# Block-compression products in small pieces between the attention's first 15 steps, and the samples behind the third head group

## The chip, the cores and the metric

One core of one Trainium2 chip. The metric is the device time of one execution in microseconds. TensorE (PE) multiplies, VectorE (DVE) and ScalarE (ACT) do the elementwise work and empty PE's result banks (PSUM, eight banks of 512 fp32 columns), GpSimd (POOL) and SyncE (SP) mainly issue transfers. Each engine works through its own queue in order; the queues meet only at semaphores.

## The reference, cut to what matters

Two layers, each a token mixer and a mixture of experts. The change lies in the mixer, in its third branch (nsa): attention over compressed blocks, over selected blocks and over a sliding window, for a prompt of 512 tokens and for 8 samples of 8 tokens.

```python
def compress_blocks(x, pe, w1, b1, w2):
    n, l, h, d = x.shape
    nc = (l - CMP_LEN) // CMP_STRIDE + 1
    idx = np.arange(nc)[:, None] * CMP_STRIDE + np.arange(CMP_LEN)[None, :]
    blk = x[:, idx] + pe[None, None, :, None, :]
    blk = jnp.swapaxes(blk, 2, 3).reshape(n, nc, h, CMP_LEN * d)
    hid = jax.nn.gelu(blk @ w1 + b1)
    return hid @ w2

def nsa_mixer(q, kv_cmp, kv_sel, kv_win, gate_logits, pos0, pe, w1, b1, w2):
    ...
    kc = compress_blocks(kv_cmp[:, :, 0], pe[0], w1[0], b1[0], w2[0])
    vc = compress_blocks(kv_cmp[:, :, 1], pe[1], w1[1], b1[1], w2[1])
    ...
    p_cmp = masked_softmax(jnp.einsum('nthgd,nchd->nhgtc', qg, kc), cmask)
    o_cmp = jnp.einsum('nhgtc,nchd->nthgd', p_cmp.astype(vc.dtype), vc)
    ...
    o = g[..., 0:1] * o_cmp + g[..., 1:2] * o_sel + g[..., 2:3] * o_win
```

## The kernel before

A layer runs through `front` (input projections, the small mixers, attention), `merge` (gates and branch products) and `experts`; between them stands a barrier of all engines. `front` writes one queue by hand for each engine: a project part, a mix part, an attend part.

**Mix.** PE transposes the projections (L600 to 626), makes the pooling products (L631 to 648), then the gating products, which need the normalised v (L650 to 663), then all 32 products of the block compression in one run (L665 to 676: keys and values, two halves each, 8 products of 324 columns per half, into banks 0 to 3), the pooling projection (L678 to 683), the gate rows and the keys of the blocks (L685 to 693). DVE's part is `mix_vector` (L1079), with the gelu of the compression in `gelu_in` and `gelu_out` (L1135 to 1155).

**Attend.** The work is a list of 40 `units` (L417 to 420), walked in steps by all engines. Most units are a prompt tile t (3, 2, 1, 0: 512 to 128 keys), one of four head groups i, and a branch. "cs" and "cmp" are the compressed scores of all heads; `samples` are six units for the samples. In step n PE makes `scores(n)`, `transposes(n-3)` and `values(n-4)`; ACT makes `copies(n-3)` (transposed probabilities out of PSUM) and `probs(n)` (exponentials); DVE makes `row_max(n)` and `scale(n-1)`. Score products alternate between two pairs of banks, so `scores(n)` waits for the exponentials of two units before. `GROUPS` are four head groups and the samples; their outputs alternate between banks 6 and 7 (L773), and ACT's `output` empties a bank when its group is done. At the end of each head group the compressed branch is added in the same bank (L807 to 813). `PIECES_AT` (L434) are the steps behind the samples' last value product at which ACT and DVE split the merge's first operands, two of weights and four of x, each into a high and a low part.

**Transfers.** SP issues, behind the projections: the compression's weights, 24 stores of new rows and kept states, then the store of the normalised v of the samples (`o_gmlp_s`, L516), whose landing is vn_stored; then, once the compression is done (L518 to 521), 16 loads of selected rows, the window rows and the merge's first weights. In the kernel before, DVE's `cmp_shift` (L1217) and SP wait for vn_stored.

Of the kernel before, what the change touches and what calls it, by code (L numbers as in the profile page):

```python
# [315 lines left out]
def front(k):  # L316
# [23 lines left out]
    u_done, u1_out, x_ready, th_ready, hid_ready = (sem("cmp_u_done"), sem("cmp_u1_out"), sem("cmp_x_ready"),  # L340
                                                    sem("cmp_tanh_ready"), sem("cmp_hid_ready"))
    gr_out, kc_done, kc_out = sem("gate_rows_out"), sem("kc_done"), sem("kc_out")
    vc_done, vc_out = sem("vc_done"), sem("vc_out")
# [6 lines left out]
    o_done, o_out = sem("o_done"), sem("o_out")  # L350

    with ExitStack() as ctx:
# [12 lines left out]
        with ExitStack() as early:  # L365
            def se(name, shape, dt=F32):
                return early.enter_context(sbuf(nc, name, shape, dt))
            XT = se("XT", [128, 2, CS // 2, NKV, UW])
# [5 lines left out]
                     se("cmp_pages_b", [128, NKV, 2, 512])[:, :, :, :]]  # L374
            rt = vn[:, :, :].rearrange("p i c -> p (i c)").rearrange("p (a c) -> p a c", a=4)
            with ExitStack() as rings:
                if l == 0:

                    rings.enter_context(sbuf(nc, "below_z_w", [128, 1500], F32))
                    k.z_ring, k.z_ring_low = two_types(nc, rings, "z_w_ring", [128, RING, 2 * CW])  # L380
                    k.z_ring_high = rings.enter_context(sbuf(nc, "z_w_high_part", [128, HRING, 2 * CW], F32R))
# [5 lines left out]
            u1 = se("u1", [128, 4, UW])  # L387
        dT = k.oT[:, 0:2, :]
        spare = k.oT[:, 4:8, :].rearrange("p a t -> p (a t)")
        bx, bt, hid = (spare[:, n * 4 * NB:(n + 1) * 4 * NB].rearrange("p (n m) -> p n m", n=4) for n in range(3))  # L390
        hrep = spare[:, 12 * NB:12 * NB + NKV * 4 * 32].rearrange("p (h i c) -> p h i c", h=NKV, i=4)
# [19 lines left out]
        CMP_BANKS = [[0, 1], [2, 3]]  # L411
# [23 lines left out]
        assert PIECES_AT[-1] + 1 < NA  # L435
# [27 lines left out]
        def _(sp):  # L463
# [54 lines left out]
            sp.wait_ge(u_done, 2)  # L518
            sp.wait_ge(x_ready, 2)
# [76 lines left out]
        def mix_tensor(pe):  # L596
# [53 lines left out]
            pe.wait_ge(masked, 1)  # L650
            pe.wait_ge(vn_ready, 1)
# [13 lines left out]
            pe.wait_ge(w1_in, 16)  # L665
            pe.wait_ge(pages_sorted, 5)
            pe.wait_ge(t_out, 10)
# [18 lines left out]
            for g in range(2):  # L686
                pe.matmul(ps[:, 7, 24 * g:24 * g + 24], c["gsel"][0:NS, g * 128:(g + 1) * 128],
                          k.gates[0:NS, NT, :], start=True, stop=True)
            pe.wait_ge(hid_ready, 1)
            for h in range(NKV):  # L690
                last = pe.matmul(ps[h * HD:(h + 1) * HD, 7, 256:256 + NB], k.s["w2"][:, 0:64], hid[:, h, :],
                                 start=True, stop=True)
            last.then_inc(kc_done, 1)

        def attend_tensor(pe):
            def scores(n):
# [5 lines left out]
                if m < 2:  # L702

                    pe.wait_ge(x_ready, m + 1)
# [63 lines left out]
            def values(n):  # L768
# [4 lines left out]
                bank = 6 + gr % 2  # L773
                first = n == first_of[gr]
                if first and gr == 0:

                    pe.wait_ge(vc_out, 1)
                elif first and gr == 1:
                    pe.wait_ge(gr_out, 1)
                elif first:  # L780
                    pe.wait_ge(o_out, gr - 1)
# [25 lines left out]
                if n == last_of[gr]:  # L807
                    if kind == "kv":
# [6 lines left out]
            def cmp_scores(bank):  # L815

                pe.wait_ge(kc_out, 1)
# [11 lines left out]
            def cmp_values():  # L829

                pe.wait_ge(hid_ready, 3)
                pe.wait_ge(y_out, 1)
                for h in range(NKV):
                    pe.matmul(ps[:, 6, h * HD:(h + 1) * HD], hrep[:, h, :, :].rearrange("p i c -> p (i c)"),
                              k.s["w2"][:, 64:128], start=True, stop=True)
                    last = pe.matmul(ps[:, 6, 128 + h * HD:192 + h * HD], hid[:, 2 + h, 32:NB], k.s["w2"][:, 64:128],
                                     start=True, stop=True)
                last.then_inc(vc_done, 1)
# [12 lines left out]
        def _(pe):  # L851
            project_tensor(pe)
            mix_tensor(pe)
            attend_tensor(pe)
# [59 lines left out]
        def mix_scalar(act):  # L914
# [20 lines left out]
            for kv in range(2):  # L935
                pair = slice(2 * kv, 2 * kv + 2)
                act.wait_ge(u_done, kv + 1)
# [1465 lines left out]
```

## Time and profile before

| | us |
|---|---|
| median of 3 runs (lowest, highest) | 1554.57 (1552.34, 1555.91) |
| the profiled execution: its span | 1557.7 |
| layer 1, from the end of the pooling products to the end of attention | 131.48 to 266.66 |
| layer 2, the same | 904.75 to 1043.86 |

The profile gives no other time of its execution than the span; it lies 3.1 us above the median of the runs. Times in the rows are microseconds from the span's start. The granted clock is a share of full speed, 2.4 GHz; the lower of TensorE's two levels, 1.2 GHz, is 0.50, and a value between them is a stretch that saw both.

### The profile page before, as it was taken

The numbers are of one execution on the slowest core, as the hardware profiler recorded it, in microseconds if no ns is written. First come the engines' busy times: TensorE is split into PE (matmuls) and PEld (weight loads), VectorE is DVE, ScalarE is ACT, GpSimd is POOL, SyncE is SP. The second block draws the span as 40 slices with busy tenths as digits, with TensorE's granted clock in tenths as the row PEclk, the third lists the DMA queues.
The fourth block names the chain that finished last, engine by engine and source line by source line (L and its number), as shares of the span: only waits on it lengthen the run. The fifth ranks groups of instructions, "written<-read, shape, count | busy, mean of one in ns | idle before, by whom it ended". The sixth has DMA issues, their size and how long they took to land. (4 is left out here: it accounts for less than half of the span.)

```text
span 1557.7 us, 23011 instructions
## 1 busy us (share of the span) xinstructions
PE 1435.5 (92%) x9168; PEld 1169.0 (75%) x9168; DVE 801.4 (51%) x1351; ACT 612.7 (39%) x1156; POOL 173.0 (11%) x152
## 2 busy tenths in 40 slices
PE   7999899999999969989499999999999999699886
PEld 6897566999997747656378966669999977476553
DVE  3224767433334777566542266664333346775566
ACT  3322568322221236555224325773222212366550
POOL 3011000000000112223012210000000001123221
PEclk9999999999999879999699997999999998799998
DMA  8234401222223659997324143012222246599963
GB/s 277 77 123 158 142 2 33 85 84 92 72 78 149 250 207 347 353 312 236 105 85 142 55 171 129 1 47 83 72 92 77 74 167 227 211 343 354 310 206 129
DMA packets 55861, 239.75 MB, mean 154 GB/s; under 512 B 11718, under 2 KB 19796, under 8 KB 45964
## 3 DMA queue, kind: packets, MB, share of 16 engines
q1 hardware_dynamic: 44716, 216.08, 38.7%
q0 software_dynamic: 11040, 22.21, 6.1%
q8 instruction: 73, 1.20, 0.3%
q14 instruction: 32, 0.26, 0.1%
HBM read 224.55 MB, written 34.49 MB: 166 GB/s over the span
## 5 line engine op out<-in xcount | busy, mean ns | idle before, releaser
L1435 PE MATMUL ps<-xT_high,w_high 128*128 128x288 f32 x704 | 208.0, 295 | 0.0
L1436 PE MATMUL ps<-xT_low,w_high 128*128 128x288 f32 x704 | 207.2, 294 | 0.0
L1437 PE MATMUL ps<-xT_high,w_ring_low 128*128 128x288 f32 x704 | 206.3, 293 | 0.0
L1533 ACT ACTIVATE tanh_gate<-ps 128x576 f32<-128x576 f32 x48 | 31.3, 652 | 295.0 <-PE ps L1437 295.0
L1437 PEld LDWEIGHTS ps<-xT_high,w_ring_low 128*128 128x128 f32 x704 | 132.6, 188 | 0.0
L1436 PEld LDWEIGHTS ps<-xT_low,w_high 128*128 128x128 f32 x704 | 132.5, 188 | 0.0
L1435 PEld LDWEIGHTS ps<-xT_high,w_high 128*128 128x128 f32 x704 | 132.1, 188 | 0.0
L1852 PE MATMUL ps<-down,hidT 128*128 128x512 f32 x256 | 117.3, 601 | 4.4 <-ACT hidT L1903 2.4
L1327 POOL TENSOR_TENSOR ln_rs<-ln_mv,const 128x1 f32<-128x1 f32 (+1 forms) x20 | 17.5, 874 | 879.7 <-DVE ln_mv L1322 879.7
L1585 DVE SCALAR_TENSOR_TENSOR branch_part<-tanh_gate,ps 128x576 f32<-128x576 f32 x32 | 24.1, 754 | 175.7 <-ACT tanh_gate L1533 175.7
L557 PE MATMUL ps<-z_w_high_part,oT_low 128*128 128x454 f32 x260 | 96.8, 372 | 8.5 <-DVE z_w_ring_low L1041 8.5
L2048 DVE TENSOR_TENSOR gate_up_low<-gate_up,oT_low 128x1024 fp32r<-128x1024 f32 x66 | 76.5, 1220 | 54.0 <-ACT oT_low L1890 54.0
L1835 PE MATMUL ps<-gate_up_low,rowsT_high 128*128 128x512 f32 x256 | 102.4, 400 | 0.0
L1041 DVE TENSOR_TENSOR z_w_ring_low<-z_w_ring,z_w_high_part 128x908 fp32r<-128x908 f32 (+1 forms) x34 | 34.1, 1006 | 122.7 <-ACT z_w_high_part L871 122.5
L558 PE MATMUL ps<-z_w_ring_low,oT_low 128*128 128x454 f32 x260 | 96.3, 371 | 0.0
L559 PE MATMUL ps<-z_w_high_part,xT_low 128*128 128x454 f32 x260 | 96.2, 370 | 0.0
L2048 DVE TENSOR_TENSOR gate_up_low<-gate_up,xT_low 128x1024 fp32r<-128x1024 f32 x64 | 74.1, 1218 | 42.6 <-ACT xT_low L1890 42.4
L1560 DVE TENSOR_TENSOR w_ring_low<-w_ring,w_high 128x1280 fp32r<-128x1280 f32 (+2 forms) x52 | 79.7, 1533 | 21.2 <-ACT w_high L1517 19.7
L1852 PEld LDWEIGHTS ps<-down,hidT 128*128 128x128 f32 x256 | 46.8, 193 | 52.5 <-issue 52.4
L963 ACT ACTIVATE probs<-ps,row_max 128x128 f32<-128x128 f32 (+4 forms) x152 | 78.6, 531 | 17.0 <-DVE row_max L1182 16.8
L1182 DVE TENSOR_REDUCE row_max<-ps 128x2 f32<-128x1024 f32 (+3 forms) x76 | 60.7, 800 | 44.6 <-PE ps L723 33.2
L980 ACT COPY probsT<-ps 128x128 f32<-128x128 f32 (+3 forms) x152 | 57.2, 426 | 44.1 <-PE ps L763 38.5
(368 smaller groups left out, 3333.4 us busy)
## 6 DMA issues: line engine op xcount, KB each, us to landing
gate_up<-in_we SPq DMA_DIRECT2D x34, 2048.0 KB, 12.6
down<-in_we SPq DMA_DIRECT2D x32, 1024.0 KB, 10.4
w_ring<-in_wm SPq DMA_DIRECT2D x28, 640.0 KB, 4.1
z_w_ring<-in_wtm SPq DMA_DIRECT2D x30, 454.0 KB, 4.1
w_ring<-in_wm SPq DMA_DIRECT2D x16, 768.0 KB, 4.5
w<-in_w SPq DMA_DIRECT2D x2, 2048.0 KB, 9.4
sel_pages<-in_sel_pages SPq DMA_DIRECT2D x32, 128.0 KB, 2.0
win_rows<-in_win_rows SPq DMA_DIRECT2D x2, 2048.0 KB, 7.9
```

The lines of the kernel that those rows point to most:

```text
L557: pe.matmul(out, w[0], x[0], start=first, stop=False)
L558: pe.matmul(out, w[0], x[1], start=False, stop=False)
L559: return pe.matmul(out, w[1], x[0], start=False, stop=last)
L963: act.activation(P[:, m % 3, h, 0:w], ps[:, bank + h, 0:w], ACT.Exp, bias=mx[:, m % 3, h:h + 1], accum_out=den[:, m % 3, h:h + 1]).then_in ...
L1182: dve.tensor_reduce(mx[:, m % 3, :], ps[:, bank:bank + 2, 0:w], AX.X, ALU.max, negate=True).then_inc(max_ready, 1)
L1435: pe.matmul(out, w[0], x[0], start=first, stop=False)
L1436: pe.matmul(out, w[0], x[1], start=False, stop=False)
L1437: return pe.matmul(out, w[1], x[0], start=False, stop=last)
L1560: return dve.tensor_tensor(low, src, high.bitcast(F32), ALU.subtract)
L1835: last = pe.matmul(out, xTH[:, kk, :], guL[:, ch.slot, cols], start=False, stop=(kk == KT_D - 1))
L1852: last = pe.matmul(ps[:, YB + n, :], hT[:, f, :], dw[:, ch.dslot, f * D + n * 512:f * D + (n + 1) * 512], start=(f == 0), stop=(f == 1))
L2048: dve.tensor_tensor(guL[:, ch.slot, cols], gu[:, ch.raw, cols], guH[ch.side][:, cols].bitcast(F32), ALU.subtract).then_inc(w_lo, 1)
```

## The change

The 32 compression products move from the mix into the attend part. `cmp_product` puts 3, 3, and then 2 per step at the end of steps 0 to 14 (`U_CALLS`), all of them into bank 7, one half after the other; ACT copies each half out (`cmp_u_out`), DVE and ACT make the gelu at steps 7, 8 and 15, 16, and PE makes the blocks' keys and values at step 17. Score products 0 and 1 and row maximum 0 are called from the mix (`also`). Head group 2 now holds "cs" and "cmp"; the order of the groups is 0, 1, 2, samples, 3, and their banks are 6, 6, 7, 6, 7. Groups 0 and 1 are emptied without the compressed branch; PE makes it later into bank 6 (`late_cmp`, steps 28 and 29) and DVE adds it (`late_add`). `PIECES_AT` follows the samples, to steps 37 to 42. SP's loads of selected rows wait for all 32 products, the merge's weights for the blocks' values. Buffers move in SBUF: the probabilities lie where the normalised v is, and the first exponential waits for vn_stored.

```diff
+        U_CALLS = [3, 3] + 13 * [2]
+        U_ENDS = [2, 6, 10, 14]
+        KC_AT, VC_OUT_AT = U_ENDS[3] + 3, U_ENDS[3] + 4
...
-        first = heads(0)
+        third = heads(2)
...
-        units = (first[0:4] + [("cs", 0, 0, 0)] + first[4:7] + [("cmp", 0, 0, 0)] + first[7:]
-                 + heads(1) + samples + heads(2) + heads(3))
+        units = (heads(0) + heads(1) + third[0:4] + [("cs", 0, 0, 0)] + third[4:7] + [("cmp", 0, 0, 0)] + third[7:]
+                 + samples + heads(3))
...
-        GROUPS = (0, 1, "s", 2, 3)
+        GROUPS = (0, 1, 2, "s", 3)
+        OUT_BANK = (6, 6, 7, 6, 7)
+        LATE_CMP = (0, 1)
+        LATE_AT = [CMP_AT + LAG_T + 1 + i for i in LATE_CMP]
...
-            sp.wait_ge(u_done, 2)
-            sp.wait_ge(x_ready, 2)
+            sp.wait_ge(cmp_done, U_DONE)
             sp.wait_ge(vn_stored, 16)
...
+            sp.wait_ge(cmp_done, VC_DONE)
             for u in range(FIRST_M):
...
             pe.wait_ge(masked, 1)
+            scores(0)
             pe.wait_ge(vn_ready, 1)
...
-            for kv in range(2):
-                if kv == 1:
-                    pe.wait_ge(d_out, 1)
-                for a in range(2):
-                    for j in range(CS // 2):
-                        last = pe.matmul(ps[:, CMP_BANKS[kv][a], 0:2 * UW].rearrange("p (h m) -> p h m", h=2),
-                                         w1[:, kv, a * CS // 2 + j, :], XT[:, kv, j, :, :],
-                                         start=(j == 0), stop=(j == CS // 2 - 1))
-                last.then_inc(u_done, 1)
-
+            scores(1)
             pe.wait_ge(mix_out, 1)
...
+        def cmp_product(pe, call):
+            seg, j = call // 8, call % 8
+            kv, a = seg // 2, seg % 2
+            if call == 0:
+                pe.wait_ge(w1_in, 16)
+                pe.wait_ge(pages_sorted, 5)
+                pe.wait_ge(gr_out, 1)
+            elif j == 0:
+                pe.wait_ge(cmp_out, seg)
+            last = pe.matmul(ps[:, 7, 0:2 * UW].rearrange("p (h m) -> p h m", h=2), w1[:, kv, a * 8 + j, :],
+                             XT[:, kv, j, :, :], start=(j == 0), stop=(j == 7))
+            if j == 7:
+                last.then_inc(cmp_done, 1)
...
                 elif first:
-                    pe.wait_ge(o_out, gr - 1)
+                    pe.wait_ge(o_out, {1: 1, 3: 2, 4: 3}[gr])
+                    if gr == 3:
+                        pe.wait_ge(late_out, len(LATE_CMP))
...
+            def late_cmp(i):
+                if i == 0:
+                    pe.wait_ge(o_out, 2)
+                    pe.wait_ge(pt_out, 2 * nth_t[CMP_AT] + 2)
+                else:
+                    pe.wait_ge(late_out, i)
+                for h in range(NKV):
+                    last = pe.matmul(ps[h * HD:(h + 1) * HD, 6, :], k.vblk[:, h, i, :], PTc[:, h, :], start=True, stop=True,
+                                     skip_group_check=True)
+                last.then_inc(late_done, 1)
...
+            also(scores)
             for n in range(NA + LAG_V):
-                if n == 2:
+                if n == KC_AT:
                     cmp_values()
-                if n < NA:
+                if 2 <= n < NA:
                     scores(n)
                 if 0 <= n - LAG_T < NA:
                     transposes(n - LAG_T)
+                if n < len(U_CALLS):
+                    for call in range(sum(U_CALLS[:n]), sum(U_CALLS[:n + 1])):
+                        cmp_product(pe, call)
+                if n in LATE_AT:
+                    late_cmp(LATE_AT.index(n))
                 if n >= LAG_V:
                     values(n - LAG_V)
...
                 act.wait_ge(max_ready, m + 1)
+                if m == 0:
+
+                    act.wait_ge(vn_stored, 16)
...
+            def late_add(i):
+                dve.wait_ge(late_done, i + 1)
+                dve.tensor_tensor(k.oT[:, 4 + i, 0:SEQ], k.oT[:, 4 + i, 0:SEQ], ps[:, 6, :], ALU.add).then_inc(late_out, 1)
...
+            also(row_max)
+            for n in range(PIECES_AT[-1] + 2):
+                if 1 <= n < NA:
                     row_max(n)
...
+                if n - 1 in U_ENDS[1::2]:
+                    gelu_in(U_ENDS.index(n - 1) // 2)
...
                 if n >= 1:
                     scale(n - 1)
+                if n - 2 in U_ENDS[1::2]:
+                    gelu_out(U_ENDS.index(n - 2) // 2)
+                if n - 1 in LATE_AT:
+                    late_add(LATE_AT.index(n - 1))
```

## Rows read from the trace of the kernel before

**Rows 1.** Busy time by stretch: stretch, length, busy us of PE, PEld, DVE, ACT, POOL, PEclk, DMA share.

```profile
131.48:266.66 135.18, 127.99 (x1140) 83.20 (x1140) 89.88 (x202) 79.97 (x259) 0.00 (x0) 0.97 0.19 66
904.75:1043.86 139.11, 133.75 (x1141) 88.69 (x1140) 88.69 (x201) 80.70 (x259) 0.00 (x0) 0.93 0.19 64
...
194.00:230.60 36.60, 36.60 (x458) 23.34 (x454) 22.70 (x57) 26.49 (x99) 0.00 (x0) 1.00 0.01 2
```

**Rows 2.** PE's timeline: start, us, engine, line, operation, count [idle before, releaser].

```profile
133.23 1.09 PE L657 MATMUL ps<-wmT,vn 128*64 128x128 f32 x16 [1.75 <-issue]
...
162.91 0.28 PE L716 MATMUL ps<-mask 128*128 128x128 bf16 x2 [1.38 <-ACT probs L963]
...
181.59 1.20 PE L763 MATMUL ps<-const,probs 128*128 128x128 f32 x6 [2.67 <-ACT probsT L980]
...
904.98 1.09 PE L657 MATMUL ps<-wmT,vn 128*64 128x128 f32 x16 [0.23 <-issue]
...
933.10 0.29 PE L716 MATMUL ps<-mask 128*128 128x128 bf16 x2 [1.38 <-ACT probs L963]
```

**Rows 3.** Busy time by stretch, behind three gaps, with the granted clock.

```profile
133.23:136.83 3.60, 3.60 (x41) 2.91 (x41) 1.36 (x3) 0.00 (x0) 0.00 (x0) 0.68 0.63 251
181.55:186.40 4.85, 4.81 (x29) 2.86 (x29) 1.71 (x5) 2.25 (x7) 0.00 (x0) 0.65 0.95 381
933.10:947.43 14.33, 14.33 (x79) 12.59 (x79) 7.85 (x23) 5.06 (x17) 0.00 (x0) 0.52 0.50 136
```

**Rows 4.** SP's timeline of issues, and the landing of L516.

```profile
127.09 10.69 SPq L505 DMA_DIRECT2D out_o_sel_s<-z  x1
...
146.61 0.47 SPq L516 DMA_DIRECT2D out_o_gmlp_s<-vn  x1
158.90 17.44 SPq L524 DMA_DIRECT2D sel_pages<-in_sel_pages  x16
...
919.98 0.49 SPq L516 DMA_DIRECT2D out_o_gmlp_s<-vn  x1
...
DMA to landing us min/median/max: 2.2/2.3/2.5
```

**Rows 5.** PE's timeline: prices of the compression and of its neighbours.

```profile
154.91 1.02 PE L681 MATMUL ps<-oT,small 128*128 128x512 f32 x2
...
157.66 0.49 PE L691 MATMUL ps<-oT,small 128*64 128x160 f32 x4
...
160.43 0.43 PE L834 MATMUL ps<-small,oT 128*128 128x64 f32 x2
...
907.56 17.71 PE L673 MATMUL ps<-XT,w 128*128 128x324 f32 x64
```

**Rows 6.** ACT's and DVE's timelines, and groups by line (busy, mean ns, idle before).

```profile
161.40 0.69 ACT L963 ACTIVATE probs<-ps,row_max 128x512 f32<-128x512 f32 x1 [2.52 <-DVE row_max L1182]
...
256.83 0.58 ACT L995 COPY oT<-ps 128x512 f32<-128x512 f32 x1
...
146.85 0.22 DVE L1141 SCALAR_TENSOR_TENSOR cmp_bias<-ps,small,u 128x1 f32<-128x1 f32 x1 [6.96 <-ACT u L938]
...
148.60 0.49 DVE L1148 SCALAR_TENSOR_TENSOR oT<-oT 128x320 f32<-128x320 f32 x1
...
L1182 DVE TENSOR_REDUCE row_max<-ps 128x2 f32<-128x1024 f32 x16 | 19.5, 1222 | 19.2 <-PE ps L723 19.2
...
L1199 DVE TENSOR_SCALAR probs<-probs,den_inverse,gates 128x256 f32<-128x256 f32 x32 | 11.8, 410 | 0.6
...
L2219 DVE TENSOR_TENSOR x<-x,ps 128x512 f32<-128x512 f32 x8 | 5.2, 681 | 3.6 <-PE ps L2265 3.6
```

**Rows 7.** ACT's and DVE's timelines: one split each; busy time of the last steps.

```profile
250.58 1.15 ACT L1005 CAST xT_high<-xT 128x1152 fp32r<-128x1152 f32 x1
...
252.97 1.35 DVE L1256 TENSOR_TENSOR xT_low<-xT,xT_high 128x1152 fp32r<-128x1152 f32 x1
...
255.82:267.30 11.48, 10.77 (x108) 7.11 (x106) 5.96 (x17) 8.73 (x30) 0.00 (x0) 1.00 0.01 2
```

More of the change, by code:

```diff
@@ L686, in mix_tensor, with attend_tensor @@
             for g in range(2):
[L687 to L695, printed above, removed]
+                last = pe.matmul(ps[:, 7, 24 * g:24 * g + 24], c["gsel"][0:NS, g * 128:(g + 1) * 128],
+                                 k.gates[0:NS, NT, :], start=True, stop=True)
+            last.then_inc(gr_done, 1)
+        def cmp_product(pe, call):
[11 more added lines that the diff above has]
+                last.then_inc(cmp_done, 1)
+        def attend_tensor(pe, also):
             def scores(n):
@@ L772, in values @@
                 gr = group[n]
-                bank = 6 + gr % 2
+                bank = OUT_BANK[gr]
                 first = n == first_of[gr]
                 if first and gr == 0:
-                    pe.wait_ge(vc_out, 1)
-                elif first and gr == 1:
-                    pe.wait_ge(gr_out, 1)
+                    pe.wait_ge(y_out, 1)
+                elif first and gr == 2:
+                    pe.wait_ge(hid_ready, VC_OUT)
+                    pe.wait_ge(cmp_out, KC_OUT)
                 elif first:
-                    pe.wait_ge(o_out, gr - 1)
+                    pe.wait_ge(o_out, {1: 1, 3: 2, 4: 3}[gr])
+                    if gr == 3:
+                        pe.wait_ge(late_out, len(LATE_CMP))
                 pe.wait_ge(pt_out, 2 * nth_t[n] + 2)
@@ L807, in values @@
                 if n == last_of[gr]:
-                    if kind == "kv":
+                    if kind == "kv" and i not in LATE_CMP:
                         pe.wait_ge(pt_out, 2 * nth_t[CMP_AT] + 2)
@@ L1165, in mix_vector @@
             last.then_inc(y_out, 1)
-            gelu_out(1)
-            dve.wait_ge(hid_ready, 2)
-            dve.tensor_copy(hrep[:, :, :, :], hid[:, 2:4, 0:32].unsqueeze(2).broadcast_to([128, NKV, 4, 32])).then_inc(hid_ready, 1)
-        def attend_vector(dve):
-            step = k.dve.after
+            dve.wait_ge(gr_done, 1)
+            for g in range(2):
+                for h in range(NKV):
+                    rows = ps[:, 7, 24 * g + 12 * h:24 * g + 12 * h + 12].rearrange("p (i c) -> p c i", i=4)
+                    last = dve.tensor_tensor(gt[:, g, h, :, :], rows, c["rowhead"].unsqueeze(1).broadcast_to([128, 3, 4]),
+                                             ALU.mult)
@@ new lines, in mix_vector, with attend_vector, gelu_in, gelu_out @@
+            last.then_inc(gr_out, 1)
+            dve.wait_ge(gr_out, 1)
+            dve.tensor_reduce(k.gsr[:, :, :, :].rearrange("p g h c -> p (g h c)"),
+                              gt[:, :, :, :, :].rearrange("p g h c i -> p (g h c) i"), AX.X, ALU.add)
+        def attend_vector(dve, also):
+            step = k.dve.after
+            s = k.s
+            def gelu_in(kv):
+                dve.wait_ge(cmp_out, 2 * kv + 2)
+                for h in range(2):
+                    n = 2 * kv + h
+                    step(dve.scalar_tensor_tensor(bias[:, n:n + 1], U[:, 0, n, NB:NB + 1], s["b1"][:, kv:kv + 1],
+                                                  U[:, 1, n, NB + 1:NB + 2], ALU.add, ALU.add))
+                    last = dve.scalar_tensor_tensor(bx[:, h, :], U[:, 0, n, 0:NB], bias[:, n:n + 1], U[:, 1, n, 1:NB + 1],
+                                                    ALU.add, ALU.add)
+                step(last)
+                step(dve.scalar_tensor_tensor(bt[:, :, :], bx[:, :, :], 0.044715, bx[:, :, :], ALU.mult, ALU.mult))
+                dve.scalar_tensor_tensor(hid[:, 2 * kv:2 * kv + 2, :], bt[:, :, :], 1.0, bx[:, :, :], ALU.add, ALU.mult
+                                         ).then_inc(x_ready, 1)
+            def gelu_out(kv):
+                dve.wait_ge(th_ready, kv + 1)
+                dve.scalar_tensor_tensor(hid[:, 2 * kv:2 * kv + 2, :], bt[:, :, :], 1.0, bx[:, :, :], ALU.add, ALU.mult
+                                         ).then_inc(hid_ready, 1)
+                if kv == 1:
+                    dve.wait_ge(hid_ready, 2)
+                    dve.tensor_copy(hrep[:, :, :, :], hid[:, 2:4, 0:32].unsqueeze(2).broadcast_to([128, NKV, 4, 32])
+                                    ).then_inc(hid_ready, 1)
+            def late_add(i):
+                dve.wait_ge(late_done, i + 1)
+                dve.tensor_tensor(k.oT[:, 4 + i, 0:SEQ], k.oT[:, 4 + i, 0:SEQ], ps[:, 6, :], ALU.add).then_inc(late_out, 1)
@@ L1199, in scale @@
                     dve.tensor_scalar(p, p, rden[:, m % 3, h:h + 1], gate, ALU.mult, ALU.mult).then_inc(scaled, 1)
-            def gate_rows():
-                dve.wait_ge(kc_out, 1)
-                for g in range(2):
-                    for h in range(NKV):
-                        rows = ps[:, 7, 24 * g + 12 * h:24 * g + 12 * h + 12].rearrange("p (i c) -> p c i", i=4)
-                        last = dve.tensor_tensor(gt[:, g, h, :, :], rows, c["rowhead"].unsqueeze(1).broadcast_to([128, 3, 4]),
-                                                 ALU.mult)
-                last.then_inc(gr_out, 1)
-                dve.wait_ge(gr_out, 1)
-                dve.tensor_reduce(k.gsr[:, :, :, :].rearrange("p g h c -> p (g h c)"),
-                                  gt[:, :, :, :, :].rearrange("p g h c i -> p (g h c) i"), AX.X, ALU.add)
             def cmp_shift():
```

137 lines of the change are left out of this document (64 added, 73 removed).

## The prediction

> **What bounds the kernel now.** I read the busy time by stage first, then TensorE's (PE's) own timeline for its gaps, then what each gap waited for, and last the queue of SyncE (SP). The stretch that the change rewrites runs from the end of the pooling products to the end of attention, once per layer: 131.48 to 266.66 and 904.75 to 1043.86. PE is busy for 127.99 of 135.18 us and 133.75 of 139.11, while VectorE (DVE) and ScalarE (ACT) stand at 60 to 66% [rows 1]. From 194 to 230.6 PE has no gap at all [rows 1]. So PE's queue sets the end of this stage, and only two kinds of time can be won: PE's gaps, 7.2 us in layer 1 and 5.4 in layer 2, and the time lost at a granted clock below 1.00, about 135.18 x 0.03 = 4.1 and 139.11 x 0.07 = 9.7 us. Together 11.3 + 15.1 = 26.4 us. That is the ceiling of any regrouping that leaves PE's work as it is, and this one does: the same 32 block-compression products, masks, scores and value products.
>
> The gaps are few [rows 2]: 1.75 us ahead of the gating products at 133.23 (normalised v not ready; 0.23 in layer 2), 1.38 at the third score product (162.91 and 933.10, waiting for ACT's exponentials), 2.67 behind the compressed-score step (181.59), and the rest, 1.4 us in layer 1, in pieces of half a microsecond and less. Behind some of them the clock stood at 1.2 GHz for a while: it cost 3.60 x 0.32 = 1.2 us, 4.85 x 0.35 = 1.7 us, and in layer 2, behind the 1.38 gap, 14.33 x 0.48 = 6.9 us [rows 3].
>
> **The change, part by part.** The sums go by the profiled execution's span, 1557.7 us, 3.1 above the median of the runs; I add the difference to the median.
>
> *Products taken off the front.* 32 products in 17.71 us are 0.55 us each [rows 5]. Moved between steps they still occupy PE, which is full there, so the move itself is worth nothing; it is worth the gaps it fills. Filled: 1.28 of layer 1's 1.75 (score product 0 now stands there), and the 1.38.
>
> *The wait that decides.* The probabilities now lie where the normalised v lay, so the first exponential (unit 0) waits for vn_stored, the landing of the store of v. Nothing on PE or DVE sets that moment; SP's queue does. The store is SP's 26th issue behind the projections, and one issue ahead of it holds SP for 10.69 us; it is issued at 146.61 in layer 1 and 919.98 in layer 2 and lands 2.3 us later [rows 4]. In the kernel before nobody notices: the first exponential starts only at 161.40 [rows 6]. The change doesn't touch this queue ahead of the store. Behind the wait on ACT stand all later exponentials and the first copy of the compression result; DVE waits for the sums, and PE, after products 0 to 5, at score product 2, which needs unit 0's bank. The exponentials of a 512-column unit take 1.5 us from first start to PE's release (161.40 [rows 6] to 162.91 [rows 2]). PE resumes at 146.61 + 2.3 + 1.5 = 150.4, and at 923.8. Until then it has, from the pool's end: two score products 2.34 and the pooling projection with the gate rows 2.75 (together 154.91 to 160.43 less 0.43 for the keys), gating products 2.58 (904.98 to 907.56), six compression products 3.32 [rows 2, 5]: 11.0 us. Idle: 150.4 - 131.48 - 11.0 = 7.9 us, and 923.8 - 904.75 - 11.0 = 8.1. That contains the smaller new waits for mix_out and for gr_out, which cost nothing beyond it. The restart then runs at the lower clock: 1.7 us, as behind the 2.67 gap; bounds 0 and 6.9 [rows 3].
>
> *Group 1 in group 0's bank.* Values of unit 8 (step 12) wait for the copy of group 0's output, which stands on ACT behind the exponentials of unit 12. After score product 12: row maximum 1.22, exponentials 1.5, copy 0.58 [rows 6], 3.3 us; PE has six transposes (1.20 at the lower clock [rows 2], some 0.7) and two products (1.1). 1.5 us of gap; bounds 0 and 2.
>
> *Keys and values of the blocks, step 17.* They stand ahead of score product 17 and wait for DVE's last gelu piece. From score product 15 on DVE has a small row maximum (0.4), gelu input (2.2), a scaling (0.9), a 1.22 us row maximum, a scaling (0.7), gelu output 0.5 and the repeat 0.3: 6.2 us, by the gelu, row-maximum and scaling sizes of [rows 6]; PE has 4.5 us of steps 15 and 16. Gap 1.7; bounds 0 and 2.2. The first gelu (steps 7 and 8) has nobody waiting; it and the ACT copies lie beside PE.
>
> *Late compression of groups 0 and 1.* Product 1 waits for DVE's addition 0, which stands behind row maximum 29 and scaling 28 (0.4 + 1.0 + 0.7; the 0.7 is a like PSUM addition [rows 6]) while PE has one 0.4 us transpose: 1.7. The samples' first values wait in the same way for addition 1 behind row maximum 30 and scaling 29 (0.8 + 0.8 + 0.7, less 0.65 of transposes): 1.7. Together 3.4; bounds 0 and 4.
> On this point the Trainium skill, Perfetto Trace Analysis, "Matmuls", says that independent groups of products should rotate through banks so that the evacuation of one lies beside the next. The change turns away from it for bank 6 and bank 7; before, rotating, the boundary of groups 0 and 1 and that of the samples lie in the stretch without a gap [rows 1]. By the rule as by the waits above this costs; the size is only from the rows.
>
> *The compressed-score step*, now in head group 2, keeps its order on all engines: 2.7 us gap and 1.7 of clock stay.
>
> *Merge pieces at steps 37 to 42.* From score product 37 to the last output ACT is busy 8.73 of 11.48 us before. Six splits of about 1.1 us come on top: 15.2 on ACT, and DVE's last subtraction (1.35) stands behind the sixth [rows 7]. The end moves from 11.5 to about 15.3: 3.8 us; bounds 0 and 4.5.
>
> *SP.* The 16 loads of selected rows now wait for product 31 (step 14): 17.4 us of issue [rows 4], wanted at step 27, over 30 us on. Free; if the cover were gone, PE would stand at the samples' scores by the difference.
>
> *Clock behind the new small gaps.* Three per layer of 1.5 to 3.4 us. Of like gaps before, some were followed by the lower clock, some not. I take 1.3 per layer; bounds 0 and 6.9.
>
> Lost after, per layer: 7.9 or 8.1 + 1.7 + 1.5 + 1.7 + 4.4 + 3.4 + 3.8 + 1.3 = 25.7 and 25.9; before 11.3 and 15.1. Difference 25.2: **1554.6 + 25.2 = 1580 us**.
>
> **Rivals.**
> 1. *Small waits absorbed.* Only vn_stored binds; steps longer by 1.1 us of products leave DVE and ACT ahead, so the waits at steps 12, 17, 29, 30, the tail and their clock vanish: 11.7 less per layer, 1556.4. For: DVE and ACT at 60 to 66%. Against: each wait is a chain that starts at a score product of the same step or the two before, so slack built up earlier doesn't shorten it.
> 2. *The store is early enough.* If v is stored before unit 0's maximum is ready, PE's early idle is about 3 us instead of 8 and the restart keeps its clock, some 14 less; with the small waits absorbed too it is 1542, on the faster side; it decides at an issue of the store before about 138. Against: 146.61 and 919.98.
> 3. *The products fit into PE's slack.* Weight loads fill 85.95 and 88.69 us of the two stretches, 64% [rows 1]. If that were PE's true load, the 26 interleaved products per layer (14.4 us) would be free: 1580 - 28.8 = 1551, faster. Against: product groups follow each other without a gap, at a constant spacing.
> The Trainium skill, Perfetto Trace Analysis, "Identifying the Most-Contended Engine", holds matmul busy time for a bad measure of PE's room, and weight-load time for a good one: by it this rival would be the forecast.
> 4. *Longer low clock.* Each layer's gaps meet one stretch like 933 to 947: 6.9 instead of 1.3, 1591.
>
> **How the numbers follow.** Forecast 0.72; rival 1 0.10 (split between no change and slower); rival 2 0.06; rival 3 0.04; rival 4 0.08. The range reaches up to rival 4 and its bounds, and down to where somewhat over half of the small waits and the tail are gone: 1565 to 1592. A measurement of this kernel tells about 0.2% (3.1 us) from no change: faster 0.09, same 0.07, slower 0.84.
>
> **What would show it.** Right: ACT's first exponential starts at the landing of the v store, near 149 and 922, and PE has a gap of about 5 us ahead of score product 2; gaps of 1 to 2 us at the first values of group 1, at the block keys, at the second late product and the samples' first values; ACT full and PE waiting for transposed probabilities over the last five steps. Wrong: an exponential well before 149, or a stretch behind the restart without gaps.

## The result, and the profile after

The changed kernel takes 1588.88 us in the median (1586.92 to 1596.32), the kernel before beside it 1553.45 (1550.43 to 1555.91): a ratio of 1.0239, 95% interval 1.0216 to 1.0262, 35.4 us slower. The forecast was 1580, between 1565 and 1592. In a second comparison the changed kernel took 1584.8, with a ratio of 1.0175 (1.0147 to 1.0204); all nine executions together have a median of 1587.3.

Busy time by stretch of the changed kernel first, both layers from the end of the pooling products to the first product of the merge; the columns are as in [rows 1].

```profile
132.00:282.58 150.58, 131.88 (x1145) 83.38 (x1141) 91.77 (x204) 81.92 (x263) 0.00 (x0) 0.95 0.17 59
927.02:1075.21 148.19, 129.89 (x1143) 82.77 (x1141) 91.76 (x204) 81.90 (x263) 0.00 (x0) 0.97 0.18 60
```

The same two stretches of the kernel before, up to the merge as well (so 1.1 us longer than in [rows 1]):

```profile
131.48:267.75 136.27, 127.99 (x1140) 83.23 (x1141) 89.88 (x202) 80.72 (x261) 0.00 (x0) 0.97 0.19 65
904.75:1044.95 140.20, 133.76 (x1142) 88.73 (x1141) 88.69 (x201) 81.47 (x261) 0.00 (x0) 0.93 0.19 64
```

Length less PE's busy time are the gaps: 8.3 and 6.4 us before, 18.7 and 18.3 after. The busy time itself grew by 3.9 in layer 1 and fell by 3.9 in layer 2; the work is the same, so that is the granted clock (0.97 to 0.95, 0.93 to 0.97). Together the stretches are 22.3 us longer. PE's timeline of layer 1 shows each gap, the answer to [rows 2]:

```profile
133.77 1.09 PE L670 MATMUL ps<-wmT,vn 128*64 128x128 f32 x16 [0.43 <-DVE vn L1165]
138.06 1.13 PE L682 MATMUL ps<-oT,small 128*128 128x512 f32 x2 [0.58 <-DVE oT L1182]
142.72 5.07 PE L702 MATMUL ps<-XT,w 128*128 128x324 f32 x12 [1.73 <-DVE gate_tmp L1201]
151.09 0.29 PE L730 MATMUL ps<-mask 128*128 128x128 bf16 x2 [3.29 <-ACT probs L1008]
...
189.51 1.09 PE L806 MATMUL ps<-probsT,z 128*64 128x128 f32 x16 [1.39 <-ACT oT L1043]
...
203.78 0.49 PE L851 MATMUL ps<-cmp_hidden,small 128*64 128x160 f32 x4 [1.59 <-DVE cmp_hidden_rep L1232]
...
227.21 1.33 PE L777 MATMUL ps<-const,probs 128*128 128x128 f32 x6 [2.66 <-ACT probsT L1025]
...
240.73 1.30 PE L869 MATMUL ps<-cmp_probsT,vblk 128*64 128x512 f32 x4 [1.67 <-DVE oT L1238]
...
247.94 0.44 PE L811 MATMUL ps<-probsT,vcs 128*64 128x128 f32 x4 [1.54 <-issue]
...
273.72 1.03 PE L777 MATMUL ps<-const,probs 128*128 128x128 f32 x6 [1.13 <-ACT probsT L1025]
...
276.34 0.82 PE L777 MATMUL ps<-const,probs 128*128 128x128 f32 x4 [0.56 <-ACT probsT L1025]
...
279.71 0.44 PE L806 MATMUL ps<-probsT,z 128*64 128x128 f32 x4 [0.47 <-ACT probsT L1025]
...
282.58 0.58 PE L1494 MATMUL ps<-xT_high,mergedT_high 128*128 128x288 f32 x1 [1.58 <-PEq L354]
```

In order: the gating products, the pooling projection, compression products 0 to 5, score product 2 (the restart), the first values of group 1, the keys of the blocks, the compressed-score step (the one gap that was there before), late product 1, the samples' first values, three waits of the last steps, the merge. Layer 2 has the same gaps, each within 0.4 us. What holds the restart stands on SP's and ACT's timelines, beside [rows 4] and [rows 6]:

```profile
125.85 0.54 SPq L517 DMA_DIRECT2D out_o_cmp_s<-z  x1
...
127.06 11.03 SPq L517 DMA_DIRECT2D out_o_sel_s<-z  x1
...
146.99 0.47 SPq L528 DMA_DIRECT2D out_o_gmlp_s<-vn  x1
...
149.58 0.69 ACT L1008 ACTIVATE probs<-ps,row_max 128x512 f32<-128x512 f32 x1 [20.88 <-DMA out_o_gmlp_s<-vn]
```

SP issues the store at 146.99, behind one issue of 11.03 us, it lands 2.5 us later, and only then does ACT's first exponential begin. (The store that holds SP for 11.03 us is of the same size, 64 KB, as the one that held it for 0.54 two issues before, so its size isn't what makes it long; what does is open.) In layer 2 the first exponential starts at 944.35, 17.3 us behind the end of the pooling products; the prediction had 17.5. The last steps, in three stretches of the changed kernel, answer [rows 7]:

```profile
267.00:272.00 5.00, 5.00 (x50) 3.36 (x46) 4.35 (x9) 4.89 (x20) 0.00 (x0) 1.00 0.00 0
272.00:277.00 5.00, 3.31 (x33) 2.07 (x30) 4.93 (x10) 5.00 (x12) 0.00 (x0) 1.00 0.01 3
277.00:282.58 5.58, 3.46 (x33) 1.78 (x31) 4.37 (x4) 4.47 (x9) 0.00 (x0) 0.99 0.01 3
```

From 272 to 277 ACT is busy without a pause and PE for 3.31 of 5 us: the bound has changed hands.

### The profile page after: what moved, and what is told of

Its sections match the earlier page's. It is cut to its first block and busy times, and to the rows that moved or that the text cites. A ratio compares the mean times of both kernels' runs of the same rounds, so it can differ in the third digit from the quotient of the medians.

```text
span 1585.6 us, 23023 instructions
## 1 busy us (share of the span) xinstructions
PE 1436.9 (91%) x9168; PEld 1163.8 (73%) x9168; DVE 804.7 (51%) x1355; ACT 614.5 (39%) x1160; POOL 171.8 (11%) x152
## 5 line engine op out<-in xcount | busy, mean ns | idle before, releaser
L1619 DVE TENSOR_TENSOR w_ring_low<-w_ring,w_high 128x1280 fp32r<-128x1280 f32 (+2 forms) x52 | 79.7, 1533 | 20.2 <-ACT w_high L1576 18.8
L1025 ACT COPY probsT<-ps 128x256 f32<-128x256 f32 (+3 forms) x152 | 57.0, 424 | 81.0 <-PE ps L777 65.8
```

Source lines behind the costliest of these rows:

```text
L1619: return dve.tensor_tensor(low, src, high.bitcast(F32), ALU.subtract)
```

## Experiments

The theory is that PE's queue sets the stage, that the moved products gain nothing there, and that the loss is the sum of new waits and of the low clock behind them. The rivals on trial: the waits are absorbed; the products fit into room that PE has anyway; the loss is clock alone. A median is over several executions and a profile shows one of them, so what of a gain a profile doesn't show is called not placed.

**The store of v by GpSimd.** SP's queue is taken out of the first wait; everything else stays.

```diff
-            sp.wait_ge(vn_ready, 1)
-            sp.dma_start(io["o_gmlp_s"][l], vn[0:NS, NT, :]).then_inc(vn_stored, 16)
...
+            pool.wait_ge(vn_ready, 1)
+            pool.dma_start(io["o_gmlp_s"][l], vn[0:NS, NT, :]).then_inc(vn_stored, 16)
```

> The changed kernel, with the store of the normalised v (o_gmlp_s) issued by GpSimd instead of at the end of SyncE's queue; nothing else. Theory (the store's place in SyncE's queue sets the restart): the first exponential starts at about 141 in layer 1 instead of 149.6, the gap of 3.3 us ahead of score product 2 goes, the six products ahead of it run at 2.4 GHz, and each layer ends 5 to 7 us earlier: 1576 us, 1.015 of before. Rival (something else is due at the same time: the gate rows, the row maxima): the first exponential moves, the restart moves by under 2 us, 1585 us or more.

Measured: 1572.42 us, 16.5 under the changed kernel, a ratio to before of 1.0119 (1.0062 to 1.0176). PE's and ACT's timelines of this kernel:

```profile
142.86 5.20 PE L702 MATMUL ps<-XT,w 128*128 128x324 f32 x12 [1.73 <-DVE gate_tmp L1201]
147.90 0.28 PE L730 MATMUL ps<-mask 128*128 128x128 bf16 x2
...
142.22 0.69 ACT L1008 ACTIVATE probs<-ps,row_max 128x512 f32<-128x512 f32 x1 [13.38 <-DMA out_o_gmlp_s<-vn]
```

The exponential starts 7.4 us earlier and score product 2 follows the products without a gap. The other gaps are unchanged to 0.05 us. The wait for the store is a cost of its own, and nothing behind it takes its place. The expectation missed one thing: the six products are as slow as before (5.20). The stretches of this profile are 145.16 and 145.49 us, 8.1 less than in the first profile of the changed kernel, and 6.2 of that are the two gaps (3.29 and 2.92 in the two layers). The other half of the 16.5 us isn't placed.

**Three of the small waits.** ACT empties the bank of group 0 or 1 ahead of the step's exponentials, DVE adds the late product ahead of the scaling, and the keys of the blocks come one step later.

```diff
-        KC_AT, VC_OUT_AT = U_ENDS[3] + 3, U_ENDS[3] + 4
+        KC_AT, VC_OUT_AT = U_ENDS[3] + 4, U_ENDS[3] + 5
...
-                if n < NA:
-                    probs(n)
                 for gr in range(len(GROUPS)):
                     if n == last_of[gr] + LAG_V + 1:
                         output(gr)
+                if n < NA:
+                    probs(n)
...
+                if n - 1 in LATE_AT:
+                    late_add(LATE_AT.index(n - 1))
                 if n >= 1:
                     scale(n - 1)
```

> The changed kernel, with three waits shortened by order alone: ScalarE empties a group's bank ahead of the exponentials of the same step, VectorE adds the late compression ahead of its scaling, and the blocks' keys and values stand one step later. Theory (each of the four gaps is a chain inside its own step): the gaps of 1.39 (first values of group 1) and 1.59 (keys) go, 1.67 and 1.54 (late product 1, samples' first values) shrink to 0.7 or 0.8: 4.7 us per layer, with 1 or 2 us of clock, 1578 us, 1.016. Rival (the gaps only move to the next product that waits for the same engine): under 3 us in all, 1586 us.

Measured: 1569.41, 19.5 under the changed kernel, ratio 1.0094 (1.0065 to 1.0123). The gaps ahead of group 1's values and of the block keys are gone, and the two at the late product are half as long; the restart is as it was. PE's timeline, layer 1:

```profile
151.99 0.39 PE L730 MATMUL ps<-mask 128*128 128x128 bf16 x2 [3.57 <-ACT probs L1008]
225.86 1.54 PE L777 MATMUL ps<-const,probs 128*128 128x128 f32 x6 [2.67 <-ACT probsT L1025]
238.33 1.08 PE L869 MATMUL ps<-cmp_probsT,vblk 128*64 128x512 f32 x4 [0.75 <-DVE oT L1238]
243.24 0.44 PE L811 MATMUL ps<-probsT,vcs 128*64 128x128 f32 x4 [0.82 <-issue]
```

So the small waits aren't absorbed. The gaps shortened here are 1.39 + 1.59 + 0.92 + 0.72 = 4.6 us per layer, 9.2 in all, and the time fell by twice that. The two stretches, 145.41 and 142.91 us, are 10.5 shorter than in the first profile of the changed kernel: 6.7 of gaps (the one ahead of score product 2 is longer here, 5.41 in layer 2) and 3.8 of busy time, which is clock. The rest of the 19.5 us isn't placed.

**Fewer products.** Of the last three halves the middle six products are left out, 18 of 32 in each layer, so that compressed keys and values are not the reference's.

```diff
+            if seg and 0 < j < 7:
+                return
```

> The changed kernel with 18 of its 32 compression products per layer left out (of the second to fourth half only the first and the last product are made, so the compressed branch is not the reference's). Theory (PE is full in these steps and each product costs its 0.55 us): 9.9 us less per layer, 18 to 20 less in all, 1570 us, 1.011. Rival (the products fit into PE's slack): no change, 1587 us or more.

Measured: 1577.37, 11.5 under the changed kernel, ratio 1.0133 (1.0071 to 1.0195). The two stretches:

```profile
131.53:278.90 147.37, 125.08 (x1109) 78.61 (x1105) 91.78 (x204) 82.24 (x263) 0.00 (x0) 0.92 0.17 60
915.79:1067.70 151.91, 132.31 (x1107) 82.53 (x1105) 91.74 (x204) 82.41 (x263) 0.00 (x0) 0.88 0.17 59
```

9.9 us of products are gone from each, and their sum is that of the changed kernel's first profile (299.3 against 298.8). Against that profile the gaps grew from 18.7 and 18.3 to 22.3 and 19.6, and the granted clock fell from 0.95 and 0.97 to 0.92 and 0.88. Against the second profile, which comes next, the stretches are 13.0 us shorter (312.3 there). That left it open whether PE has room for the products or loses at the clock what it was spared; the last experiment decides whether PE has room.

**The changed kernel again.**

> The changed kernel once more, unaltered, beside the kernels that follow. The gaps that waits set should come again to within 0.2 us each, and so the two stretches from the end of pooling to the merge's first product: 150.6 and 148.2 us in the first profile, give or take the low-clock time behind the gaps (7.5 and 4.4 us there, 2 to 10 by theory). Open is the time between the stretches, from the first merge's first product to the end of pooling in layer 2: 644.4 us in the first profile, 637.0 in the kernel before. My theory: that part is not touched by the change, the surplus of 7.4 us comes from gathers of the experts and the clock, which differ from execution to execution, and it comes out nearer to 637 to 641. The rival, that the change makes the merge or the experts dearer (the merge's first products behind the tail's gaps, its weights loaded later), gives 643 to 646 again.

Measured: 1584.8, ratio 1.0175 (1.0147 to 1.0204); the execution in the profile is its longest, 1596.2. Its two stretches, PE's timeline at layer 1's restart, and two pieces of the first stretch:

```profile
131.33:292.03 160.70, 139.17 (x1143) 86.80 (x1141) 91.85 (x204) 82.55 (x263) 0.00 (x0) 0.89 0.16 55
928.59:1080.18 151.59, 133.32 (x1144) 84.02 (x1141) 91.87 (x204) 82.03 (x263) 0.00 (x0) 0.94 0.17 59
...
142.04 3.51 PE L702 MATMUL ps<-XT,w 128*128 128x324 f32 x12 [1.73 <-DVE gate_tmp L1201]
151.66 0.40 PE L730 MATMUL ps<-mask 128*128 128x128 bf16 x2 [6.10 <-ACT probs L1008]
...
251.33:259.33 8.00, 8.00 (x70) 4.34 (x54) 2.52 (x5) 2.50 (x10) 0.00 (x0) 0.50 0.01 2
259.33:267.33 8.00, 8.00 (x60) 4.77 (x57) 3.55 (x9) 3.67 (x13) 0.00 (x0) 0.50 0.00 0
```

The gaps come again within 0.1 us, but for the restart in layer 1: the six products ran at full clock there, 3.51 instead of 5.07, behind the same gap of 1.73, and the gap behind them is 6.10 instead of 3.29, since the store's landing fixes the end of both (it landed 3.3 us behind its issue here, 2.5 there). Behind the late products and the samples' first values the clock stayed at 1.2 GHz for 16 us, which the first profile doesn't have. This was expected at 2 to 10 us of low-clock time; layer 1 here has 14. Between the stretches lie 928.59 - 292.03 = 636.6 us, as in the kernel before (637.0): the same kernel shows both 644.4 and 636.6, so the surplus of the first profile can't be put down to the change.

**The kernel before again.**

> The kernel before once more, unaltered. Its profiled execution took 1559.4 us, 5.9 above the median of its runs, and in layer 2 had 14.33 us at 1.2 GHz behind the 1.38 us gap, which layer 1 didn't have behind the same gap. If such a stretch is a chance of one execution, the two stretches from the end of pooling to the merge come out at about 136 and 134 here (136.3 and 140.2 there). The rival, that the 1.38 us gap in layer 2 always leads to it: 140 again. The time between the stretches was 637.0 and the rest behind the second one 512.8; over the seven profiles so far the first lies between 637 and 644, the second between 507 and 517, without an order by kernel, and should lie there again.

Measured: 1553.89, ratio to the other executions of the same kernel 1.0008 (0.9989 to 1.0027). Both stretches, and the 14.33 us behind layer 2's gap of 1.38:

```profile
131.55:267.84 136.29, 128.01 (x1140) 83.17 (x1141) 89.92 (x202) 80.71 (x261) 0.00 (x0) 0.97 0.19 65
904.67:1039.37 134.70, 126.42 (x1140) 82.02 (x1141) 89.92 (x202) 80.72 (x261) 0.00 (x0) 0.99 0.19 66
934.53:948.86 14.33, 14.08 (x126) 10.04 (x126) 11.42 (x30) 9.00 (x28) 0.00 (x0) 1.00 0.46 127
```

The gap of 1.38 stands there as before, and the clock behind it is 1.00, where [rows 3] had 0.52. So the gap of 1.38 alone doesn't bring the long low clock. The two executions differ ahead of it too: in layer 2 of the first profile PE waited 0.23 us ahead of the gating products [rows 2], here 1.75, as in layer 1 of both profiles, where the clock behind the gap of 1.38 is 1.00 as well. What brought the low clock is open.

**The splits twice.** At the end of attention ACT makes each of the six splits twice, the second behind the first.

```diff
+                    k.act.after(act.copy(m.first_high[:, piece, :], m.first[:, piece, :]))
...
+                k.act.after(act.copy(m.xT_high[:, 2 * q:2 * q + 2, :], k.xT[:, 2 * q:2 * q + 2, :]))
```

> The changed kernel with ScalarE doing each of the six splits of the merge's operands at the end of attention twice, one after the other (six more casts of 1.2 to 1.3 us per layer; the second waits for the first). If ScalarE sets the end of attention there, as the prediction has it, each of the added 7.4 us per layer shows, but for some 0.4 us of its slack: 12 to 15 us longer than the changed kernel. The rival: TensorE or VectorE sets the end, ScalarE has room: under 4 us.

Measured: 1603.82 (ratio 1.0314, 1.0287 to 1.0341), 14.9 over the changed kernel's first median and 19.0 over its second (1584.8), which was taken beside it. PE's waits for the transposed probabilities grow from 1.13, 0.56 and 0.47 to these (last steps of layer 1):

```profile
275.63 1.09 PE L777 MATMUL ps<-const,probs 128*128 128x128 f32 x8 [1.09 <-ACT probsT L1025]
279.64 1.04 PE L777 MATMUL ps<-const,probs 128*128 128x128 f32 x6 [2.55 <-ACT probsT L1025]
283.44 1.11 PE L777 MATMUL ps<-const,probs 128*128 128x128 f32 x4 [0.87 <-ACT probsT L1025]
```

From the exponentials of step 36 to the end of ACT's last output it is 23.1 us here (269.11 to 292.21) and 15.9 in the changed kernel (265.77 to 281.64): 7.2 of the 7.4 us added show. ACT sets the end of attention; the rival (under 4 us) is out. What the time has over the expected 12 to 15 by the second median isn't explained.

**Both edits, and the gate rows early.** First the store and the three waits together:

> The two former edits together in the changed kernel: GpSimd issues the store of the normalised v, and three waits are rearranged (group 0 and 1 emptied by ScalarE ahead of the step's exponentials, the late addition ahead of the scaling, block keys one step later). Alone they gave 16.5 and 19.5 us. If the waits are separate links in TensorE's queue the gains add: about 1588.9 - 36 = 1553, between 1548 and 1559, level with the kernel before. The rival: both gains were mostly clock and variation between executions, and the second edit finds little left; then 1563 to 1570.

Measured: 1556.01, ratio 1.0013 (0.9991 to 1.0035). The gains add: 32.9 of 16.5 + 19.5 us, or 28.8 against the changed kernel's second median, taken beside this one. The rival (1563 to 1570) is out. Then, on top of it, the two gate-row products right behind the gating products and their masking on DVE right behind mix_out, so that compression product 0 no longer waits for DVE:

```diff
+            pe.wait_ge(gates_ready, 1)
+            for g in range(2):
+                last = pe.matmul(ps[:, 7, 256 + 24 * g:280 + 24 * g], c["gsel"][0:NS, g * 128:(g + 1) * 128],
+                                 k.gates[0:NS, NT, :], start=True, stop=True)
             last.then_inc(mix_done, 1)
```

> The two edits together, and besides the two gate-row products stand ahead of the pooling projection (right behind the gating products, other columns of the same bank), VectorE masks them before it multiplies the mixer's result, so that compression product 0 no longer waits for VectorE. Theory: the 1.73 us gap ahead of product 0 goes in each layer, and with it the low clock of the six products behind it (5.07 to 5.20 us instead of 3.3): 5 to 7 us less than the two edits together, about 1547, faster than the kernel before by 0.2 to 0.6%. The rival: the gap only moves to score product 2, which waits for unit 0's exponentials, that now start 0.6 us later: at most 2 us less.

Measured: 1554.02, ratio 0.9985 (0.9967 to 1.0004). PE's timeline at the six products, and both stretches:

```profile
141.20 3.49 PE L700 MATMUL ps<-XT,w 128*128 128x324 f32 x12
...
132.39:267.77 135.38, 126.30 (x1145) 81.07 (x1141) 91.55 (x204) 82.01 (x263) 0.64 (x1) 0.99 0.19 66
910.55:1045.95 135.40, 126.34 (x1144) 81.07 (x1141) 91.53 (x204) 82.00 (x263) 0.63 (x1) 0.99 0.19 66
```

The gap of 1.73 and the low clock of the six products are gone, as the theory says, and nothing moved to score product 2. The stretches are 4.9 and 3.7 us shorter than with the two edits alone (140.27 and 139.05). The median shows only 2.0 of the 5 to 7 that were expected; outside the stretches this execution spent 1563.4 - 270.8 = 1292.6 us, and the twelve executions in profiles lie between 1279 and 1293 there, in no order by kernel. The size of this gain is open in the time, and shown in the stretch.

**One split in the merge.** In addition the last quarter of x is split at the start of the merge.

```diff
-        PIECES_AT = [last_of[GROUPS.index("s")] + LAG_V + 2 + n for n in range(FIRST_M + 4)]
+        PIECES_AT = [last_of[GROUPS.index("s")] + LAG_V + 2 + n for n in range(FIRST_M + 3)]
...
+            act.copy(xh[:, 6:8, :], k.xT[:, 6:8, :]).then_inc(x_hi, 1)
             x_high(0)
...
+            dve.wait_ge(x_hi, 4)
+            rest(k.xT_low[:, 6:8, :], k.xT[:, 6:8, :], xh[:, 6:8, :]).then_inc(x_lo, 1)
             x_low(0)
```

> The kernel with the two edits together and the early gate rows, and besides one of the six splits (the last quarter of x) is made at the start of the merge, not in the last attention step: ScalarE and VectorE have 1.2 and 1.36 us less at the end of attention, and the merge needs this quarter only some 2.4 us after its start. Theory, with ScalarE setting the end there: the merge starts 1.2 to 1.5 us earlier in each layer, 2.5 to 3 us less than without this edit, about 1551. The rival, that it comes back as a wait of the merge's first products for the last quarter: no change, 1554.

Measured: 1555.69, ratio 1.0011 (0.9991 to 1.0031): nothing gained. The stretches are 133.69 and 135.24, the gaps 8.6 and 8.8 instead of 9.1, so 0.3 to 0.5 us per layer and not 1.2 to 1.5. The expectation overlooked the order on ACT: the sixth split stands behind the last copy of probabilities, and PE waits only for the five ahead of it. PE's waits for the transposed probabilities are as before (1.13, 0.56 and 0.47 in layer 1); only the wait at the barrier ahead of the merge is shorter (1.57 to 1.10 and 1.24).

**Fewer products where few waits are left.** The 18 products again, now out of the kernel with the early gate rows; compressed keys and values are not the reference's.

> The kernel with the two edits and the early gate rows (few waits left), and 18 of the 32 compression products of each layer left out (the middle six of the last three halves; the compressed keys and values are then not the reference's). The same 18 were left out of the changed kernel, where 19.8 us of products gave only 11.5 us, and nothing at all within the two stretches, since the granted clock there fell from 0.95 and 0.97 to 0.92 and 0.88. Theory: TensorE's own work is the bound, and what was missing there was lost again to the clock behind gaps; here there are few gaps, and 18 x 0.55 us come out of each layer but for 1 to 3 us of waits that the shorter steps bring: 14 to 18 us less than with all products, 1536 to 1540. The rival, that the products lie in room of TensorE's anyway (the forecast's third rival): at most 4 us less, 1550 or more. A third way, that the shorter steps open the gaps and lower the clock again: 5 to 12 us less.

Measured: 1540.36, 13.7 under the same kernel with all products, ratio to before 0.9913 (0.9884 to 0.9942). The stretches:

```profile
131.92:258.83 126.91, 116.71 (x1108) 74.68 (x1105) 91.52 (x204) 82.17 (x263) 0.64 (x1) 0.99 0.20 70
898.81:1025.72 126.91, 116.73 (x1109) 74.60 (x1105) 91.52 (x204) 82.36 (x263) 0.63 (x1) 0.99 0.20 71
```

PE's busy time falls by 9.6 us per layer, the stretch by 8.5, and the gaps grow by 1.1, at an unchanged clock of 0.99. PE is the bound, and a product taken away is worth its time where the clock holds. The rival (1550 or more) is out; the median is 0.4 above the expected 1536 to 1540, and by the two ratios to the kernel before the gain is 11.2. That the first such kernel lost to the clock what it was spared is not shown: with 19.8 us of products gone, PE's busy time was 4.4 us under the changed kernel's first profile and 15.1 under its second, so 15.4 or 4.7 us went to the clock.

## Why the prediction was right, and where it missed

To split what was lost I take 125.1 us as PE's work at full clock (layer 1 of the kernel with one split in the merge: a granted clock of 1.00, all products in it); busy time beyond that is clock. That row, and four pieces of the changed kernel's first profile for the terms below:

```profile
131.68:265.37 133.69, 125.09 (x1145) 79.85 (x1141) 90.22 (x203) 81.05 (x262) 0.64 (x1) 1.00 0.19 67
...
142.72:147.80 5.08, 5.07 (x12) 3.10 (x12) 0.95 (x2) 0.00 (x0) 0.00 (x0) 0.69 0.31 100
151.09:156.09 5.00, 5.00 (x23) 3.39 (x24) 3.91 (x11) 2.73 (x10) 0.00 (x0) 0.66 0.00 0
227.21:232.21 5.00, 5.00 (x36) 3.65 (x38) 2.37 (x8) 2.48 (x9) 0.00 (x0) 0.66 0.01 3
...
943.02:951.02 8.00, 5.17 (x32) 3.56 (x34) 3.94 (x11) 5.69 (x19) 0.00 (x0) 1.00 0.03 8
```

| both layers, us | gaps | clock |
|---|---|---|
| before, the two profiles | 14.7, 16.6 | 11.6, 4.2 |
| after, the two profiles | 37.0, 39.8 | 11.6, 22.3 |

On the mean that is 22.8 us more of gaps and 9.0 more of clock, 31.8 in all; the medians differ by 35.4 in the first comparison and by 30.9 in the second. So the loss isn't clock alone.

- **PE's queue is the bound, and moving products is worth nothing in itself.** Right: with most of the new waits taken out again the stretches are 135.4 and 135.4, where the kernel before has 136.3 and 134.7, and the times are equal. The third rival, room in PE, falls with the last experiment. The Trainium skill, Perfetto Trace Analysis, "Identifying the Most-Contended Engine", would have PE's headroom judged by weight-load time and by MFU (the arithmetic done as a share of the peak), not by matmul busy time. Weight loads fill 62% and 64% of the stretches before and 60% in the kernel from which the last experiment took products, and a product taken away still shortened the stretch; here the measurement goes against the page, as far as weight-load time is concerned. (The prediction's 85.95 us of weight loads is the mean of both layers; layer 1 has 83.20 [rows 1]. And VectorE and ScalarE stand at 58 to 66%, not 60 to 66%. No price hangs on either.)
- **The restart.** Predicted 18.9 and 19.1 us behind the pooling products (150.4 and 923.8), measured 19.1 and 18.8. Its make-up was a little off: behind the gap of 1.73 the six products ran at a clock of 0.69 (5.07 us, not 3.32), and they took 1.75 us of the idle time; in the second profile they ran at full clock behind the same gap. The total hardly changes, because the landing sets it. The low clock behind the restart: predicted 1.7; from 151.09 to 156.09 the clock is 0.66, 1.7 us, but behind layer 2's restart (945.85) it is 1.00. The second rival's condition, a store issued before about 138, isn't met at 146.99; with the store issued by GpSimd it is, and the time fell by 16.5 where the rival had some 14.
- **Group 1, block keys, the late products.** Predicted 1.5, 1.7 and 3.4; measured 1.39, 1.59 and 1.67 + 1.54. The first rival, that they are absorbed, is out.
- **The compressed-score step.** Predicted 2.7 and 1.7 of clock; 2.66, and a clock of 0.66 from 227.21 to 232.21, 1.7.
- **The tail.** Predicted 3.8. From the exponentials of step 36 (255.49 before, 265.77 after) to the end of ACT's last output (267.29 and 281.64) it is 11.8 and 15.9: 4.1. On PE's queue it is less: its gaps there are 1.13, 0.56 and 0.47 us, and from score product 37 (254.97 and 266.44) to the merge's first product (267.75 and 282.58) it is 12.8 and 16.1, 3.4 longer. Of these 0.5 were not in the sum: the merge starts 1.58 instead of 1.10 us behind PE's last product, because VectorE's last subtraction ends at 282.10.
- **The two terms that were mis-sized are both clock.** Behind the new small gaps I took 1.3 us per layer. Charge each layer 1.7 for the restart, 1.7 for the compressed-score step and 1.75 where the six products ran slow: 1.7, nothing, 10.7 and 3.1 us are left in the four layers, 3.8 on the mean. The other term is the base, which had 6.9 us for the long low clock in layer 2 that the same kernel didn't show again.
- **The sum against the measurement.** The forecast lost 51.6 against 26.4 us; with the 1.1 us ahead of the merge in both it is 53.8 against 28.6, and the mean of the two profiles each is 55.3 against 23.5. So the base was 5.1 too high: 2.3 because clock was taken as the length times what the granted clock lacks (13.8, where busy time beyond 125.1 shows 11.6), the rest because the second profile lost less. Behind the change 1.5 are missing: 4.0 too little for the clock (13 against 17, the slow products counted with it), and 2.5 too much for gaps, nearly all of it in the tail. That these two nearly cancel is luck. Together that explains 6.6 of the 10.2 us by which the first comparison exceeds the forecast difference of 25.2; the rest lies within the spread of the medians (30.9 and 35.4). The execution that served as the base was also further from the median than the 3.1 us I took: in every other profile the run's time is about 1.7 us above its span, so it was near 1559.4. The fourth rival, a long low clock behind the change's own gaps, is what layer 1 of the second profile shows.

## What to carry to other kernels

Where an engine's queue is full, spreading its work over the steps gains nothing; look instead at what the new order makes each queue wait for, and price a moved buffer by the transfer that must land first, with everything queued ahead of its issue. A bank used again while its emptying stands behind the step's other work, a late addition behind a scaling, a split on an engine that is busy anyway: each is small and none was absorbed, and low-clock time came with them (9.0 us beside 22.8 of gaps, on the mean of two profiles). Take two profiles of the same kernel before building a sum on a clock term.

## What the runs showed of the hardware

The same 64 KB store landed 1.9 to 3.3 us behind its issue by SP (seven profiles, both layers) and 6.9 to 8.3 behind its issue by GpSimd (five profiles), and was still the better way, since GpSimd issued it at 134.15 and SP at 146.99. What made SP late is mostly one issue: a store of the same size held it for 10.7 to 11.4 us in every profile in which SP issues the late store, and the one two issues earlier for 0.5 to 0.8; why is not shown. The granted clock behind a gap of 1.38 us was 0.52 over 14.33 us in one layer and 1.00 in the three others of the two profiles. And 19.8 us of products taken from a kernel with few gaps shortened its two stretches by 17.0 us; taken from one full of short gaps, they left the stretches 0.5 us longer than in one profile of that kernel and 13.0 shorter than in the other.
